# Value projections with 512 weight columns per matmul instead of 256

**Profile.** The page is one execution under the profiler, slowest core; times in us unless marked ns, Lnnn a source line. Parts: engine busy times, 40 slices in busy tenths (PEclk is TensorE's granted clock), DMA queues, the critical chain, the costliest instruction groups (busy, mean ns, idle before and its releaser), DMA issues.

```text
span 2378.1 us, 46666 instructions
## 1 busy us (share of the span) xinstructions
PE 2323.3 (98%) x18598; PEld 2266.4 (95%) x18598; DVE 1729.8 (73%) x2838; ACT 1178.4 (50%) x1733; POOL 98.2 (4%) x196
## 2 busy tenths in 40 slices
PE   8999999999999999999999999999899999999998
PEld 8999999999999999999999999989888999999997
DVE  6667899867667866899967766777445777666666
ACT  4335454565445444554455544445454565445564
POOL 0000020000000000021000000000000000000000
PEclk9999999999999999999999999997799999999999
DMA  8775555246775876565425777343122455353552
GB/s 305 240 240 190 182 170 174 80 133 201 244 238 198 276 238 224 166 186 168 134 70 179 248 238 233 131 151 114 47 72 72 151 184 182 128 168 122 181 184 97
DMA packets 114082, 412.31 MB, mean 173 GB/s; under 512 B 13984, under 2 KB 14112, under 8 KB 113696
## 3 DMA queue, kind: packets, MB, share of 16 engines
q1 hardware_dynamic: 96768, 352.26, 44.6%
q0 software_dynamic: 16896, 56.64, 7.8%
q10 hardware_dynamic: 288, 1.57, 0.2%
HBM read 403.07 MB, written 1.05 MB: 170 GB/s over the span
## 4 chain that ended last, share of the span: by engine, by line
PE 92%; DVE 6%; ACT 2%; issue 0%; DMA 0%; DVEq 0%; SPq 0%; ACTq 0%
PE bank L516 90%; PE bank L701 1%; DVE arena L1673 1%; DVE w_lo L1470 1%; DVE rinv L1506 0%; ACT w_hi L1046 0%; ACT arena L1355 0%; DMA vecs<-vectors 0%; DVE arena L1792 0%; DVE mod_w_buf L1755 0%; DVE arena L2059 0%; DVE work L2048 0%; DVE rinv L1789 0%; DVE mod_w_buf L2041 0%; ACT rinv L1069 0%
## 5 line engine op out<-in xcount | busy, mean ns | idle before, releaser
L516 PE MATMUL bank<-h_hi,w_hi 128*128 128x256 f32 x3840 | 1096.8, 287 | 12.6 <-ACT h_hi L1076 4.0
L516 PE MATMUL bank<-h_hi,w_lo 128*128 128x256 f32 x3840 | 1084.2, 284 | 0.0
L516 PE MATMUL bank<-h_lo,w_hi 128*128 128x256 f32 x3840 | 1070.8, 285 | 0.1
L1470 DVE TENSOR_TENSOR w_lo<-w_raw,w_hi 128x1024 fp32r<-128x1024 f32 x663 | 807.4, 1221 | 341.5 <-ACT w_hi L1046 336.0
L1046 ACT ACTIVATE w_hi<-w_raw 128x1024 fp32r<-128x1024 f32 x663 | 699.8, 1057 | 618.0 <-PE bank L516 617.4
L516 PEld LDWEIGHTS bank<-h_hi,w_hi 128*128 128x128 f32 x3840 | 740.3, 193 | 26.6 <-issue 15.8
L516 PEld LDWEIGHTS bank<-h_hi,w_lo 128*128 128x128 f32 x3840 | 740.4, 193 | 0.0
L516 PEld LDWEIGHTS bank<-h_lo,w_hi 128*128 128x128 f32 x3840 | 731.8, 193 | 3.7 <-DVE h_lo L1498 2.4
L516 PE MATMUL bank<-hid_hi,w_hi 128*128 128x256 f32 (+1 forms) x1168 | 333.3, 285 | 10.2 <-DVE w_lo L1470 2.8
L516 PE MATMUL bank<-hid_lo,w_hi 128*128 128x256 f32 (+1 forms) x1168 | 331.0, 283 | 0.0
L516 PE MATMUL bank<-hid_hi,w_lo 128*128 128x256 f32 (+1 forms) x1168 | 330.7, 283 | 0.0
(11 more groups left out here) (248 smaller groups left out, 2078.5 us busy)
## 6 DMA issues: line engine op xcount, KB each, us to landing
w_raw<-weights SPq DMA_DIRECT2D x663, 512.0 KB, 3.4
mod_w_buf<-mod_w POOLq DMA_DIRECT2D x96, 512.0 KB, 4.9
mod_w_buf<-arena POOLq DMA_DIRECT2D x96, 64.0 KB, 3.7
tabs<-shape_tables SPq DMA_DIRECT2D x1, 1682.0 KB, 14.2
work<-v_bias ACTq DMA_DIRECT2D x2, 768.0 KB, 4.5
x<-x_fm SPq DMA_DIRECT2D x1, 1024.0 KB, 5.4
out_fm<-x SPq DMA_DIRECT2D x4, 256.0 KB, 2.2
vecs<-vectors SPq DMA_DIRECT2D x1, 708.0 KB, 10.7
```

The costliest lines, as they stand in the source:

```text
L516: ins = pe.matmul(o, lhs, rhs, start=start, stop=stop, skip_group_check=share)
L1470: v.tensor_tensor(w_lo[:, n % SPLIT, :], w_raw[:, n % RAW, :], w_hi[:, n % SPLIT, :].bitcast(F32), ALU.subtract).then_inc(lo_ready[n % SPL ...
```

**Old kernel.**

- time, median of 3: 2379.17 us
- span of the profiled execution: 2378.1 us
- PE busy: 2323.3 us (98%), 18598 matmuls
- DVE busy: 1729.8 us (73%)
- ACT busy: 1178.4 us (50%)
- chain that ended last: PE 92%, DVE 6%, ACT 2%
- w_lo (DVE), one tile: 1221 ns, x663
- w_hi (ACT), one tile: 1057 ns, x663
- convolution tap (DVE): 477 ns, x520

**Computes.**

```python
# first block, both layers: attention over three dilation groups, 24 heads of 64
z = h @ w_in + b_in
q, k, v, glu_in, gates = jnp.split(z, [1536, 3072, 4608, 6656], axis=-1)
q = apply_rope(rmsnorm(q), cos, sin)
k = apply_rope(rmsnorm(k), cos, sin)
...                                   # banded attention per group, softmax over the groups
y_conv = conv_module(glu_in, ...)     # 31-tap depthwise convolution, norm, silu, projection
return (g_attn * y_attn + g_conv * y_conv) @ w_out

# second block, layer 0: gated recurrence and an attention of 16 heads on 4 kv heads
xr, gr, q, kc, vc, ks, vs, kw, vw, gl = jnp.split(h @ w_in, splits, axis=-1)   # vs, vw: 256 columns each
```

**Patch.** A value projection now takes lots of 512 columns. A lot has four weight tiles, each with two of the eight blocks of the inner dimension by 512 columns, and two banks, one for each half of the tokens; both banks are filled over all four tiles. There are three lots where there were six pairs in the first block, and one where there were two in the second. The last head statistics and roots are placed inside the first lot. ScalarE's and VectorE's programs follow, and the host packs the tiles in the new order.

```diff
--- before.py
+++ after.py
@@ -47,6 +47,8 @@
 MOD_BUF = 2
 SPLIT = 3
 TILE = KT * P
+LOT = 512
+V_LOTS = QT * P // LOT
 
 
 
@@ -672,18 +674,22 @@
                 mm(o, h_lo[:, kt, tok], w_hi[:, n, at], False, False, share=True)
                 mm(o, h_hi[:, kt, tok], w_lo[:, n, at], False, last, sig, share=True)
 
-            def token_pair():
-
-
-                b = pair_bank()
-                for c in range(2):
+            def token_lot(beside=None):
+
+
+                banks = [pair_bank(), None]
+                for c in range(KT // 2):
                     n = slot()
                     for tt in range(TT):
-                        for k in range(KT // 2):
-                            last = c == 1 and k == KT // 2 - 1
-                            token_product(bank[b][:, tt * SEQ:(tt + 1) * SEQ], slice(tt * P, (tt + 1) * P),
-                                          c * KT // 2 + k, n, slice(k * SEQ, (k + 1) * SEQ),
-                                          (c, tt, k) == (0, 0, 0), last, pair_full if last and tt == TT - 1 else None)
+                        if tt and beside is not None:
+                            beside(c)
+                        if banks[tt] is None:
+                            banks[tt] = pair_bank()
+                        for k in range(2):
+                            last = c == KT // 2 - 1 and k == 1
+                            token_product(bank[banks[tt]][:, :], slice(tt * P, (tt + 1) * P), 2 * c + k, n,
+                                          slice(k * LOT, (k + 1) * LOT), (c, k) == (0, 0), last,
+                                          pair_full if last else None)
                     slot_done()
 
             def branch_gates():
@@ -736,12 +742,15 @@
                     column_pair(between=(lambda: spread_roots(i - 2)) if i >= 2 else None)
                     if i >= 1:
                         qk_stats(i - 1)
-                for i in range(QT // 2):
-                    token_pair()
+                def last_heads(c):
+                    if c == 0:
+                        qk_stats(QT - 1)
+                    if c == 1:
+                        spread_roots(QT - 2)
+
+                for i in range(V_LOTS):
+                    token_lot(last_heads if i == 0 else None)
                     if i == 0:
-                        spread_roots(QT - 2)
-                        qk_stats(QT - 1)
-                    if i == 1:
                         spread_roots(QT - 1)
                 pe.wait_ge(qk_ready, w.next(qk_ready))
 
@@ -879,8 +888,7 @@
                 branch_gates()
                 pe.wait_ge(kr_ready, w.next(kr_ready))
                 k_rotated(1)
-                for i in range(2):
-                    token_pair()
+                token_lot()
                 pe.wait_ge(kr_ready, w.next(kr_ready))
 
                 for kind in range(2):
@@ -1173,10 +1181,13 @@
                         ins = act_f(sq_buf[:, i % 2, c * SEQ:(c + 1) * SEQ], half(b, c), ACT.Square, bias=bias)
                     ins.then_inc(free, 1)
                 w.skip(qk_ready, 2)
-                for i in range(QT // 2):
-                    next_pair(wait=False)
+                for i in range(V_LOTS):
                     if i == 0:
+                        state["tile"] += 1
+                        high_parts(state["tile"] + 1)
                         head_root(QT - 1)
+                    next_pair(KT // 2 - (i == 0), wait=False)
+                    next_pair(0, wait=False)
                 high_parts(state["tile"] + 2)
 
                 def exponential(u):
@@ -1296,15 +1307,15 @@
                 for m in range(KT):
                     ins = act_f(a_exp[:, m, :], th[:, m, :], ACT.Exp, scale=tiny[:, 0, m:m + 1])
                 ins.then_inc(act_link, 1)
-                b, free = next_pair()
-                act_f(vsw[:, 0, :, :], two(bank[b][:, :]), ACT.Copy).then_inc(free, 1)
+                b, free = next_pair(KT // 2)
+                act_f(vsw[:, :, 0, :], two(bank[b][:, :]), ACT.Copy).then_inc(free, 1)
                 act.wait_ge(act_link, w.next(act_link))
                 for m in range(KT):
                     ins = act_f(th[:, m, :], th[:, m, :], ACT.Tanh, scale=decay[:, m:m + 1])
                 ins.then_inc(th_ready, 1)
                 act.wait_ge(th_ready, w.next(th_ready))
-                b, free = next_pair()
-                act_f(vsw[:, 1, :, :], two(bank[b][:, :]), ACT.Copy).then_inc(free, 1)
+                b, free = next_pair(0)
+                act_f(vsw[:, :, 1, :], two(bank[b][:, :]), ACT.Copy).then_inc(free, 1)
                 act_f(amp, th, ACT.Sqrt, scale=-1.0).then_inc(amp_ready, 1)
                 state["tile"] += 1
                 high_parts(state["tile"] + 1)
@@ -1739,14 +1750,15 @@
                     q_or_k(i)
                     some_taps(TAPS_QK)
                 dve.wait_ge(v_bias_full, w.next(v_bias_full, 16))
-                for i in range(QT // 2):
-                    b, free = next_pair(2 if i else 0)
-                    v.tensor_tensor(vt[:, :, i * SEQ:(i + 1) * SEQ], two(bank[b][:, :]),
-                                    rows(v_bias[:, i * SEQ:(i + 1) * SEQ], TT), ALU.add).then_inc(free, 1)
-                    some_taps(TAPS_V - TAPS_V // 2)
-                    low_parts(state["tile"] + 2)
-                    some_taps(TAPS_V // 2)
-                    if i == 1:
+                for i in range(V_LOTS):
+                    for tt in range(TT):
+                        b, free = next_pair((KT // 2 - (0 if i else 2)) if tt == 0 else 0)
+                        v.tensor_tensor(vt[:, tt, i * LOT:(i + 1) * LOT], bank[b][:, :],
+                                        v_bias[:, i * LOT:(i + 1) * LOT], ALU.add).then_inc(free, 1)
+                        some_taps(TAPS_V - TAPS_V // 2)
+                        low_parts(state["tile"] + 2)
+                        some_taps(TAPS_V // 2)
+                    if i == 0:
                         scale_heads(QT - 1)
 
                 for u in range(units):
...
-def token_tiles(w):
+def lot_tiles(w):
 
     k, n = w.shape
-    return w.reshape(2, KT // 2, P, n // SEQ, SEQ).transpose(3, 0, 2, 1, 4).reshape(2 * n // SEQ, P, TILE)
+    return w.reshape(KT // 2, 2, P, n // LOT, LOT).transpose(3, 0, 2, 1, 4).reshape(-1, P, TILE)
...
```

More of the change, by code:

```diff
@@ L2184, in weight_tiles @@
         add(block_tiles(w[:, :qk]))
-        add(token_tiles(w[:, qk:v1]))
+        add(lot_tiles(w[:, qk:v1]))
         add(block_tiles(w[:, v1 + 2 * D_MODEL:]))
@@ L2212, in weight_tiles @@
             add(block_tiles(gl))
-            add(token_tiles(at["vs"]))
-            add(token_tiles(at["vw"]))
+            add(lot_tiles(np.concatenate([at["vs"], at["vw"]], 1)))
             gr = block_tiles(at["gr"])
```

**Estimate beforehand.** TensorE was taken to bound the kernel; 8 to 12 us lost in two attention layers, with 0.6 us saved and 2 or 3 perhaps lost in the recurrent mixer, were taken as 10 us net: 2389 us, between 2378 and 2397.

**After the run.** New time over old: 1.0119, so slower.

The changed kernel takes 2409.3 us (median of 4, 2404.6 to 2413.8), the kernel before 2380.04 us in the same comparison: a ratio of 1.0119, 95% interval 1.0106 to 1.0131, which is about 28 us slower. It was forecast slower, at 2389 us, but the time lies outside the range of 2378 to 2397.

A forecast was written before the change was run, and what follows sets the result against it.

The forecast's parts named there:

- the reason that was given: Value stages: TensorE would stop for banks VectorE drains late, outweighing 4.5 to 9 us saved; chance of slower 0.62.
- What the wide matmul saves: Value projections: 336 fewer matmul starts save 4.5 us if 0.013 us stays per matmul, 9 us if it vanishes.
- The stop at the second bank: Attention value stages: TensorE stops nearly 3 us at each of two lot boundaries per layer, awaiting VectorE's second drain.
- The stop at the first bank: Attention value stages: no wait for a lot's first bank was named, and no size given.
- The sum for the attention mixers: Value stage of each attention layer: ends 4 to 6 us later, 8 to 12 us for both.
- The head statistics: Last query/key pair, first lot: statistics come after a quarter of a pair's work, wait perhaps 2 us for ScalarE's squares.
- The recurrent mixer: Recurrent mixer: saves 0.6 us, may lose 2 or 3 because ScalarE's eight tanh begin only after the whole lot.
- The clock: Value stages: starts were reckoned at full clock; no loss to half clock was named, and no size given.

**Why the prediction was too low.**

**The main cause.** The change is slower by 1.19% (some 28 us) because of when other engines let TensorE go on, and not because of the matmuls: the same order in matmuls of 256 columns was as slow (1.32%). Both PSUM banks of a value lot are now filled over the same four weight tiles and end 1.4 us apart, while VectorE, in program order, still did three convolution taps, a low part and three taps between draining one and the other (4.1 and 4.8 us from drain to drain). With the two drains put back to back, and nothing else changed, the ratio to the kernel before fell from 1.0119 to 1.0049: 0.7%, or 17 us of the 28 (12 to 22, an estimate from the two intervals). In the traces the two attention mixers got 13.3 us shorter by it. The second cause is ScalarE's order in the recurrent mixer: with the eight tanh put ahead of the first drain alone, the ratio was 1.0076, some 7 to 10 us less. With both edits it was 1.0017, and with six taps less ahead of the first drain besides, 0.9991.

**The steps that failed.** The prediction's sum was 8 to 12 us for the two attention mixers and 1.4 to 2.4 net for the recurrent one, of which it took 10. Its own terms add up to 9.4 to 14.4, so 10 was already near the low end. Three terms were wrong: TensorE's wait for the first bank of a lot stood at nothing and was 3.0 us a layer; the recurrent mixer was 6.6 us; and the clock stood at nothing. The direction was right, and for the reason that was given.

**What the wide matmul saves: right.** The prediction took 0.013 us of each start as overhead that stays per matmul, 4.5 us for 336 fewer. The starts are 0.227 us apart for 512 columns and 0.120 for 256. In a kernel with few stops left, 512 columns in one matmul against two of 256 were worth 4.3 us (2377.53 against 2381.79), which agrees, though its interval is wide and some of it may be the clock's. The Trainium skill, "TensorE: Matmul & The Clock Gate", section "Back-to-back issue gap", gives N / 2.4 + about 2.5 ns for an isolated warm matmul, which would be 0.109 and 0.216 us; these traces have 0.120 and 0.227, so the measurement decides here. The section itself says that a stream with weight loads differs from its formula, and has about 131 ns for 512 columns there, which these traces do not bear out either. By the page's formula the saving would be 336 x 0.0025, under 1 us, an estimate.

**The stop at the second bank: right in kind and size.** The prediction had nearly 3 us at each of two boundaries in a layer. The trace of layer 0 has 2.43 and 3.10 us, and with the two drains back to back both were gone.

**The stop at the first bank: missed.** The prediction named only the second bank, though it reckoned that VectorE was busy throughout. In the changed kernel VectorE came to the first bank of the first lot late, behind the last query/key pair, its six taps and a low part (2.40 us), and to that of the second by 0.58 us: 6 us for both layers. With the drains back to back and those six taps done later, the drain waits fell from 3.0 to 0.5 us in each layer.

**The sum for the attention mixers: too small.** It was 4 to 6 us a layer, and it was 8.4 and 9.9. For layer 0 the rows give most of it: TensorE's waits rose from 2.5 us to 11.7, that is 9.2; 144 fewer starts give back 144 x 0.013 = 1.9; that makes 7.3 of the 8.4. Part of the rest is that the first matmul after a stop takes 0.34 us to the next start instead of 0.23; the other part stays open. The failed step is the hand calculation, which left out the first bank. The head statistics, set at 2 us, waited 1.3.

**The recurrent mixer: right in kind, a third of the size.** The prediction had 2 or 3 us lost and 0.6 saved, because the tanh come late. It was 6.6 us net. What it left out is that VectorE waits for the tanh in program order (5.56 us) with the low parts behind: the delay of one engine reached TensorE through the queue of another (6.07 us). Over the whole mixer TensorE's waits rose by 4.5 us (20.8 to 25.3), and the time at half clock by 6.8 us (75.1 to 81.9), which costs up to 3.2. With the tanh early the stretch was 328.3 us, against 328.8 before.

**The clock: a small term, not told of.** Three stretches of half clock (1.2 instead of 2.4 GHz, 3.4 us each) lie in the changed kernel's mixer of layer 1, where the kernel before has one of 6.8 us. The starts of long matmuls are 0.427 us apart there instead of 0.227, so 47% of a stretch is lost: 1.6 us for the 3.4 more, close to the 1.5 between 9.9 and 8.4. In layer 0 the stretches add up to the same 6.8 us in both kernels. They also change from execution to execution: with the tanh alone moved, which leaves layer 0 as it was, its mixer took 285.9 us with 17.1 us at half clock, against 282.9 with 6.8. Windows of the changed kernel, two in layer 0 and the same two in layer 1 (length, busy us of PE, PEld, DVE, ACT and POOL with counts, then the granted clock):

```profile
375.00:383.40 8.40, 3.58 (x22) 2.50 (x19) 8.35 (x18) 0.98 (x1) 0.00 (x0) 1.00 0.38 125
383.40:387.00 3.60, 3.60 (x11) 2.79 (x10) 2.72 (x5) 1.06 (x1) 0.00 (x0) 0.53 0.00 0
1129.10:1137.50 8.40, 3.58 (x22) 2.51 (x19) 8.35 (x18) 0.98 (x1) 0.00 (x0) 1.00 0.38 125
1137.50:1141.10 3.60, 3.60 (x17) 2.95 (x17) 2.72 (x5) 1.37 (x2) 0.00 (x0) 1.00 0.00 0
```

In layer 0 TensorE was at work for 3.6 us of the 8.4 ahead of the fall from 2.4 to 1.2 GHz. In layer 1 it was at work for just as long, with the same two stops (2.40 and 2.42 us), and the clock stayed at 2.4 GHz. There it fell behind a stop of 1.34 us and at the one of 3.10. So these stops did not always bring the clock down, and what decides it is not shown. The Trainium skill, the same page, section "HAM oscillation", says that a long idle gap of TensorE between bursts of matmuls brings the clock down. Here the clock fell in one case behind short stops, the longest of them 2.43 us, and in the other it did not.

**What to carry to other kernels.**

When two buffers that used to fill in turn are filled together, the consumer's program has to change with them: their drains belong next to each other, and the filler work behind both. Look in the trace for what each engine does in program order just before it frees the buffer, and also for what it would queue behind a longer wait, since a delay travels through a third engine's queue. A wide matmul is worth only its start overhead here (4.5 us, under 0.2% of the time): 1.9 us in a layer's value stage, where a single new stop cost up to 3.1. Before a small difference between two traces is given a cause, compare the stretches of half clock in both.

**What the runs showed of the hardware.**

The overhead of a start in a stream where every matmul has its own weight load was 13 ns for 256 columns and for 512 (0.120 and 0.227 us from start to start, at full clock), and the timed comparison, 4.3 us for 336 starts, agrees. At half clock the starts of 512 columns were 0.427 us apart. After two stops of 2.4 us, with six long matmuls in between, TensorE ran at half clock for 3.4 us in layer 0 of the changed kernel and at full clock in layer 1, with the same work in the 8.4 us ahead. A stretch of half clock came in the value stage too where the matmuls were of 256 columns.
